# A hybrid attention layer on eight cores: new order of the work and the loads, and a search step without a per-row value

**Profile.** The page is one execution under the profiler, slowest core; times in us unless marked ns, Lnnn a source line. Parts: engine busy times, 40 slices in busy tenths (PEclk is TensorE's granted clock), DMA queues, the critical chain, the costliest instruction groups (busy, mean ns, idle before and its releaser), DMA issues.

```text
span 253.3 us, 5071 instructions; the slowest of 8 cores (249.3 to 253.3 us)
## 1 busy us (share of the span) xinstructions
PE 234.7 (93%) x1796; PEld 208.0 (82%) x1796; DVE 196.2 (77%) x395; ACT 157.1 (62%) x488; POOL 131.6 (52%) x162
## 2 busy tenths in 40 slices
PE   8749999799999999999999999999798799999995
PEld 3539999798788898989999999998575677668985
DVE  0596787922676897998999999999999999898232
ACT  4459595563746528766969699465995448657020
POOL 2133384715008315987642379663089976898400
PEclk9999999999999999999999999999889979999999
DMA  6999409427000296047064550399920001800002
GB/s 156 302 330 328 142 1 211 132 91 166 1 0 3 84 257 160 0 128 206 2 168 166 152 183 5 78 214 214 363 103 5 0 0 38 213 4 1 3 0 83
DMA packets 16555, 29.70 MB, mean 117 GB/s; under 512 B 1169, under 2 KB 13329, under 8 KB 15506
## 3 DMA queue, kind: packets, MB, share of 16 engines
q1 hardware_dynamic: 16528, 29.38, 41.8%
q10 hardware_dynamic: 2, 0.00, 0.0%
HBM read 28.86 MB, written 0.52 MB: 116 GB/s over the span
## 4 chain that ended last, share of the span: by engine, by line
PE 39%; DVE 33%; DMA 14%; ACT 7%; issue 5%; SPq 1%; POOL 0%; DVEq 0%; ACTq 0%; POOLq 0%
PE ps L1281 10%; DVE selmask L1053 10%; DMA w_raw<-in_w_chunks 10%; PE ps L1277 9%; DMA x_in<-in_x 4%; DVE w_low L1011 4%; PE ps L1399 3%; PE ps L1449 3%; PE ps L1461 3%; PE ps L1321 3%; PE ps L1240 2%; ACT attention L973 2%; PE ps L1434 2%; PE ps L1406 2%; DVE topk_state L1074 2%
## 5 line engine op out<-in xcount | busy, mean ns | idle before, releaser
L703 POOL TENSOR_TENSOR w_low<-w_raw,w_high 128x512 fp32r<-128x512 f32 x36 | 51.8, 1440 | 34.6 <-ACT w_high L782 32.1
L1281 PE MATMUL ps<-w_high,ht_parts 128*128 128x256 f32 (+1 forms) x384 | 51.5, 288 | 0.0
L1281 PEld LDWEIGHTS ps<-w_high,ht_parts 128*128 128x128 f32 x384 | 48.1, 196 | 0.3
L1053 DVE TENSOR_SCALAR_CACHE_REDUCE selmask<-score,topk_state 128x1024 bf16<-128x1024 f32 x33 | 44.0, 1334 | 1.0
L769 ACT ACTIVATE junk<-ps 128x64 bf16<-128x64 f32 (+2 forms) x74 | 16.8, 246 | 18.7 <-PE ps L1281 18.7
L1281 PE MATMUL ps<-w_low,ht_parts 128*128 128x256 f32 (+1 forms) x192 | 26.4, 280 | 0.0
L670 POOL TENSOR_SCALAR ssq<-ssq 128x1 f32<-128x1 f32 (+2 forms) x24 | 6.9, 289 | 36.1 <-ACT va L803 18.5
L1281 PEld LDWEIGHTS ps<-w_low,ht_parts 128*128 128x128 f32 x192 | 24.3, 192 | 0.0
L782 ACT ACTIVATE w_high<-w_raw 128x2048 fp32r<-128x2048 f32 x10 | 19.4, 1938 | 4.4 <-DMA w_raw<-in_w_chunks 4.4
L671 POOL TENSOR_TENSOR ssq<-ssq,minus_half 128x1 f32<-128x1 f32 (+2 forms) x24 | 20.7, 861 | 2.5
L1281 PE MATMUL ps<-w_high,hq_parts 128*128 128x256 f32 (+1 forms) x160 | 21.9, 289 | 0.0
(11 more groups left out here) (193 smaller groups left out, 545.2 us busy)
## 6 DMA issues: line engine op xcount, KB each, us to landing
w_raw<-in_w_chunks SPq DMA_DIRECT2D x16, 1024.0 KB, 7.9
x_in<-in_x SPq DMA_DIRECT2D x8, 512.0 KB, 12.8
attention<-in_lines SPq DMA_DIRECT2D x8, 256.0 KB, 7.2
w<-in_w_cmp SPq DMA_DIRECT2D x1, 1024.0 KB, 6.1
wo_raw<-in_w_chunks SPq DMA_DIRECT2D x1, 1024.0 KB, 7.7
w_raw<-in_w_narrow SPq DMA_DIRECT2D x1, 896.0 KB, 9.9
attention<-in_lines SPq DMA_DIRECT2D x4, 192.0 KB, 7.1
x_in<-in_xq SPq DMA_DIRECT2D x1, 512.0 KB, 10.4
```

Of the source, the lines that this page charges most:

```text
L703: nc.gpsimd.tensor_tensor(lo.bitcast(F32R), raw, hi, ALU.subtract).then_inc(s_wlo_pool, 1)
L1053: link(nc.vector.tensor_scalar(selmask[:, :], score, at, start, op, ALU.add, accum_out=into))
L1281: last = mm(bank[:, 0:w.shape[1]], h.bitcast(F32R), w, start=begin, stop=end)
```

**Old kernel.**

| | before |
|---|---|
| median of 3 runs | 254.8 us (254.34 to 256.54) |
| profiled execution: its time, and its span on the slowest core | 255.09 us, 253.3 us |
| spans of the cores | 249.3 to 253.3 us |
| TensorE (PE) busy | 234.7 us, 93% |
| VectorE (DVE) busy | 196.2 us, 77% |
| ScalarE (ACT) busy | 157.1 us, 62% |
| GpSimd (POOL) busy | 131.6 us, 52% |
| chain of waits | PE 39%, DVE 33%, DMA 14%, ACT 7% |

**Computes.**

```python
h = rms_norm(x, norm_g[l])
proj = h @ w_in[l]
(q_a, c_kv, q_idx, k_idx, w_idx, z_a,
 q_b, k_cmp, v_cmp, k_slc, v_slc, k_win, v_win, g_b, z_b) = jnp.split(proj, PROJ_SPLITS, axis=-1)
...
dots = jnp.einsum('bqhd,bsd->bqhs', qi, k_idx).astype(jnp.float32) * IDX_SCALE
score = jnp.einsum('bqh,bqhs->bqs', wi, jax.nn.relu(dots))
score = jnp.where((s_pos[None, :] <= t[:, None])[None], score, NEG_INF)
_, sel = lax.top_k(score, k_top)
...
o = gb[..., 0:1] * o_c + gb[..., 1:2] * o_s + gb[..., 2:3] * o_w
...
y = jnp.concatenate([o_a * jax.nn.silu(z_a), o_b * jax.nn.silu(z_b)], axis=-1)
x = x + y @ w_out[l]
```

**Patch.**

`ORDER` and `ATTENTION` have new orders, in which some parts, copies and scalings are done by another engine. The loads stand in a list `LOADS` with an order of its own. GpSimd's root for a unit has an event of its own (`rt`). A search round forms its next trial value from two tensors and a constant. The diff, without most lines of the two orders:

```diff
 ORDER = """
-scale.0 root.0 scale.1 high.dve.SM low.dve.SM.0 sq.0 spread root.1 sq.1 root.2 x.0 sq.2 scale.2 x.1 low.dve.SM.1 sq.3
-scale.3 x.2 root.3 high.act.QI0 sq.4 sq.5 scale.4 gains root.4 root.5 sm.0 x.3 sm.1 scale.5 x.4 norm.sm.0
-low.dve.QI0.0 root.6 sm.2 sq.6 tr.sm.0 norm.sm.1 scale.6 low.dve.QI0.1 high.act.QI1 x.5 sm.3 low.dve.QI1.0 sq.7
...
-bit.26 ks.0 up.0 high.dve.QA0 high.act.QB1 bit.25 low.pool.QB1.0 norm.ks.0 low.pool.QB1.1 qb.0 low.pool.QB1.2 ks.1
-norm.up.0 low.pool.QB1.3 cmp up.1 low.pool.QA0.0 bit.24 low.pool.QA0.1 add bit.23 bit.22 norm.ks.1 bit.21
-low.pool.QA0.2 tr.ks.0 bit.20 bit.19 up.2 ks.2 gate.0 low.pool.QA0.3 cmpout rows.qb.0 norm.up.1 norm.ks.2 qb.1 bit.18
...
+scale.0 spread root.0 root.1 scale.1 sq.0 sq.1 x.0 scale.2 sq.2 xv.1 high.act.SM root.2 sq.3 low.dve.SM.0 sq.4
+low.dve.SM.1 scale.3 gains root.3 root.4 scale.4 sq.5 x.2 rt.sm.0 rt.sm.1 sm.0 sm.1 x.3 scale.5 high.act.QI0 norm.sm.0
+low.dve.QI0.0 norm.sm.1 low.dve.QI0.1 sq.6 xv.4 sm.2 root.5 high.dve.QI1 scale.6 root.6 x.5 rt.sm.2 qi.0 low.dve.QI1.0
...
+low.pool.QB1.1 bit.28 ks.1 low.pool.QB1.2 low.pool.QB1.3 bit.27 rt.up.1 high.act.QA0 bit.26 cmp rt.up.2 norm.up.0 up.1
+bit.25 tr.ks.0 bit.24 bit.23 up.2 low.dve.QA0.0 bit.22 low.dve.QA0.1 norm.ks.1 bit.21 norm.up.1 bit.20 add tr.up.0
...
 """
 
+LOADS = """
+x.0 eye x.1 x.2 c.SM x.3 small x.4 x.5 c.QI0 x.8 x.6 c.QI1 x.7 c.KC causal cmp_small c.QB0 c.KS cmp_weights c.QB1
+c.QA0 c.QA1 c.Z0 c.Z1 c.KW c.Z2 c.Z3 strip.c strip.w strip.a strip.b c.O0 c.O1 c.O2 c.O3 x_res
+"""
+
 ATTENTION = """
-qk.0 qk.1 qk.2 high.act.O0 dscale.0 qk.3 dscale.1 dscale.2 qk.4 low.pool.O0.0 qk.5 t.0 dscale.3 qk.6 t.1 low.pool.O0.1
-pscale.4 qk.7 pscale.5 low.pool.O0.2 pv.0 select.1 t.2 t.3 pv.1 qk.8 low.pool.O0.3 pscale.7 qk.9 tv.4 pv.2 pv.3
...
+qk.0 qk.1 pscale.0 qk.2 pscale.1 high.act.O0 qk.3 pscale.2 qk.4 qk.5 low.pool.O0.0 tv.0 dscale.3 qk.6 t.1 qk.7
+low.pool.O0.1 low.pool.O0.2 pscale.4 t.2 pscale.5 pv.0 low.pool.O0.3 low.pool.O1.0 select.1 t.3 qk.8 dscale.6 pv.1 t.4
...
 """
...
-                load_x(0)
-                sp.dma_start(eye, c_line).then_inc(s_eye, 16)
-                load_x(1)
-                load_chunk(CH_SM)
-                sp.dma_start(o_small[:, :], small).then_inc(s_small, 16)
-                for n in range(2, 4):
-                    load_x(n)
-                load_chunk(CH_QI0)
...
+                for what, n in loads:
+                    if what == "x":
+                        load_x(n)
+                    elif what == "chunk":
+                        load_chunk(n)
...
-                if unit[0] == "ks":
-                    return
...
-                elif what == "unit":
-                    if units[n] in norm_no:
-                        root_unit(units[n])
+                elif what == "root":
+                    root_unit(n)
...
+                    if m == 0:
+                        pool.wait_ge(s_acc, NH)
+                        pool.wait_ge(s_tp, turn_of["compress", 0] + 2)
...
                 if bit:
-                    link(nc.vector.tensor_scalar(cur, cur, drop, 1 << (bit - 1), ALU.bitwise_xor, ALU.bitwise_or))
+                    link(nc.vector.scalar_tensor_tensor(out=cur, in0=drop, scalar=1 << (bit - 1), in1=cur, op0=ALU.bitwise_or,
+                                                        op1=ALU.bitwise_xor))
                 else:
-                    link(nc.vector.tensor_scalar(cur, cur, drop, None, ALU.bitwise_xor))
+                    link(nc.vector.tensor_tensor(cur, cur, drop, ALU.bitwise_xor))
```

More of the change, by code:

```diff
@@ L144, in lay_out_small @@
             "lines": np.ascontiguousarray(lines)}
-EVENTS = {"sq": "square_x", "root": "root_x", "scale": "scale_x", "x": "x", "norm": "norm", "tr": "tr", "out": "out",
+EVENTS = {"sq": "square_x", "root": "root_x", "scale": "scale_x", "x": "x", "norm": "norm", "rt": "root", "warm": "warm", "tr": "tr", "out": "out",
           "rest": "rest", "high": "high", "low": "low", "score": "score", "bit": "bit", "gate": "gate", "search": "search",
@@ L168 @@
 ORDER = """
-scale.0 root.0 scale.1 high.dve.SM low.dve.SM.0 sq.0 spread root.1 sq.1 root.2 x.0 sq.2 scale.2 x.1 low.dve.SM.1 sq.3
-scale.3 x.2 root.3 high.act.QI0 sq.4 sq.5 scale.4 gains root.4 root.5 sm.0 x.3 sm.1 scale.5 x.4 norm.sm.0
-low.dve.QI0.0 root.6 sm.2 sq.6 tr.sm.0 norm.sm.1 scale.6 low.dve.QI0.1 high.act.QI1 x.5 sm.3 low.dve.QI1.0 sq.7
-norm.sm.2 qi.0 root.7 xv.6 norm.sm.3 scale.7 sq.8 tr.sm.1 low.dve.QI1.1 root.8 high.dve.KC tr.qi.0 scale.8 sm.4 sm.5
-x.7 norm.sm.4 qi.1 norm.sm.5 tr.sm.3 tr.sm.2 x.8 low.pool.KC.0 low.pool.KC.1 sm.6 sigmoid norm.sm.6 sm.7 tr.sm.5
@@ L174 @@
-tr.sm.6 norm.sm.7 low.pool.KC.2 low.pool.KC.3 tr.qi.1 tr.sm.4 kc.0 tr.sm.7 rest.kc.0 score.0 score.1 score.2 score.3
-high.dve.KS kc.1 out.kc.0 low.dve.KS.0 score.4 high.act.QB0 pos score.5 kc.2 low.dve.KS.1 out.kc.1 score.6 out.kc.2
-low.pool.QB0.0 score.7 search out.kc.3 bit.30 low.pool.QB0.1 low.pool.QB0.2 low.pool.QB0.3 bit.29 bit.28 kc.3 bit.27
-bit.26 ks.0 up.0 high.dve.QA0 high.act.QB1 bit.25 low.pool.QB1.0 norm.ks.0 low.pool.QB1.1 qb.0 low.pool.QB1.2 ks.1
-norm.up.0 low.pool.QB1.3 cmp up.1 low.pool.QA0.0 bit.24 low.pool.QA0.1 add bit.23 bit.22 norm.ks.1 bit.21
@@ new lines @@
+low.dve.SM.1 scale.3 gains root.3 root.4 scale.4 sq.5 x.2 rt.sm.0 rt.sm.1 sm.0 sm.1 x.3 scale.5 high.act.QI0 norm.sm.0
+low.dve.QI0.0 norm.sm.1 low.dve.QI0.1 sq.6 xv.4 sm.2 root.5 high.dve.QI1 scale.6 root.6 x.5 rt.sm.2 qi.0 low.dve.QI1.0
+sq.7 tr.sm.0 tr.sm.1 rt.sm.3 sm.3 x.6 low.dve.QI1.1 sq.8 root.7 norm.sm.2 sm.4 norm.sm.3 scale.7 sigmoid tr.sm.2
+rt.sm.4 sm.5 root.8 scale.8 norm.sm.4 x.7 rt.sm.5 qi.1 xv.8 high.act.KC norm.sm.5 tr.sm.4 sm.6 norm.sm.6 sm.7
+low.pool.KC.0 pos tr.qi.1 rt.sm.6 tr.sm.5 norm.sm.7 tr.sm.3 kc.0 low.pool.KC.1 tr.sm.6 tr.qi.0 tr.sm.7 rest.kc.0
@@ new lines @@
+score.0 score.1 score.2 high.dve.KS rt.sm.7 low.pool.KC.2 score.3 kc.1 low.dve.KS.0 score.4 score.5 out.kc.0 kc.2
+out.kc.1 low.pool.KC.3 low.dve.KS.1 score.6 score.7 low.pool.QB0.0 kc.3 qb.0 low.pool.QB0.1 out.kc.2 search
+low.pool.QB0.2 low.pool.QB0.3 out.kc.3 rt.up.0 ks.0 bit.30 up.0 bit.29 norm.ks.0 high.act.QB1 low.pool.QB1.0
+low.pool.QB1.1 bit.28 ks.1 low.pool.QB1.2 low.pool.QB1.3 bit.27 rt.up.1 high.act.QA0 bit.26 cmp rt.up.2 norm.up.0 up.1
+bit.25 tr.ks.0 bit.24 bit.23 up.2 low.dve.QA0.0 bit.22 low.dve.QA0.1 norm.ks.1 bit.21 norm.up.1 bit.20 add tr.up.0
@@ new lines @@
+bit.19 ks.2 gate.0 cmpout norm.ks.2 rows.qb.0 rt.up.3 bit.18 norm.up.2 high.dve.QA1 qb.1 qa.0 rt.up.4 up.3 ks.3
+low.dve.QA1.0 low.dve.QA1.1 tr.qb.0 tr.up.1 tr.ks.1 norm.ks.3 high.dve.Z0 norm.up.3 up.4 ks.4 qa.1 low.dve.Z0.0 bit.17
+tr.up.2 low.dve.Z0.1 tr.ks.2 rt.up.5 tr.kc.0 bit.16 bit.15 tr.up.3 low.dve.Z1.0 norm.ks.4 norm.up.4 ks.5 up.5
+low.dve.Z1.1 high.act.Z1 norm.ks.5 bit.14 norm.up.5 tr.ks.3 z.0 ks.6 bit.13 tr.ks.5 up.6 tr.ks.4 tr.up.4 low.dve.KW.0
+rows.qb.1 z.1 norm.ks.6 high.act.KW norm.up.6 ks.7 rt.up.6 low.dve.KW.1 tr.qb.1 rows.qa.0 tr.up.5 tr.up.6 up.7 bit.12
@@ new lines @@
+rt.up.7 low.pool.Z2.0 rows.qa.1 kw.0 rt.kw.0 tr.ks.6 norm.ks.7 bit.11 bit.10 kw.1 norm.up.7 bit.9 norm.kw.0 bit.8
+rt.kw.1 low.pool.Z2.1 kw.2 bit.7 rt.kw.2 bit.6 tr.up.7 low.pool.Z2.2 bit.5 rt.kw.3 tr.ks.7 high.act.Z3 norm.kw.1
+low.pool.Z2.3 kw.3 tr.kw.0 norm.kw.2 tr.qa.1 rt.kw.4 bit.4 rt.kw.5 low.pool.Z3.0 kw.4 kw.5 norm.kw.3 bit.3 norm.kw.4
+bit.2 rt.kw.6 bit.1 kw.6 kw.7 rt.kw.7 tr.kw.2 norm.kw.5 tr.kw.1 bit.0 low.pool.Z3.1 norm.kw.6 tr.kw.3 norm.kw.7
+tr.qa.0 z.2 low.pool.Z3.2 tr.kw.7 z.3 tr.z.0 select.0 low.pool.Z3.3 tr.kw.6 tr.kw.4 tr.kw.5 tr.z.1
@@ L189 @@
+"""
+LOADS = """
+x.0 eye x.1 x.2 c.SM x.3 small x.4 x.5 c.QI0 x.8 x.6 c.QI1 x.7 c.KC causal cmp_small c.QB0 c.KS cmp_weights c.QB1
+c.QA0 c.QA1 c.Z0 c.Z1 c.KW c.Z2 c.Z3 strip.c strip.w strip.a strip.b c.O0 c.O1 c.O2 c.O3 x_res
 """
 ATTENTION = """
-qk.0 qk.1 qk.2 high.act.O0 dscale.0 qk.3 dscale.1 dscale.2 qk.4 low.pool.O0.0 qk.5 t.0 dscale.3 qk.6 t.1 low.pool.O0.1
-pscale.4 qk.7 pscale.5 low.pool.O0.2 pv.0 select.1 t.2 t.3 pv.1 qk.8 low.pool.O0.3 pscale.7 qk.9 tv.4 pv.2 pv.3
-low.pool.O1.0 t.5 t.6 pv.4 dscale.8 low.pool.O1.1 dscale.6 qk.10 select.2 t.7 select.3 t.8 low.pool.O1.2 low.pool.O1.3
@@ L195 @@
[L195 to L199, removed]
@@ L200 @@
-low.pool.O3.3 qk.29 pv.21 dscale.27 t.25 t.26 pv.22 dscale.26 y.1 pv.23 pv.24 pscale.28 pv.25 t.27 t.28 qk.30 qk.31
-pscale.30 tv.29 ylow.1 pv.26 pscale.31 pv.27 pv.28 pscale.29 outb.0 outb.1 t.30 pv.29 t.31 t.32 pv.30 y.0 pv.31 pv.32
-ylow.0
-"""
+qk.0 qk.1 pscale.0 qk.2 pscale.1 high.act.O0 qk.3 pscale.2 qk.4 qk.5 low.pool.O0.0 tv.0 dscale.3 qk.6 t.1 qk.7
+low.pool.O0.1 low.pool.O0.2 pscale.4 t.2 pscale.5 pv.0 low.pool.O0.3 low.pool.O1.0 select.1 t.3 qk.8 dscale.6 pv.1 t.4
+t.5 select.2 pscale.7 low.pool.O1.1 pv.2 pv.3 qk.9 low.pool.O1.2 t.6 dscale.8 pv.4 t.7 qk.10 pv.5 t.8 t.9
@@ new lines @@
+low.pool.O1.3 t.10 select.3 dscale.9 select.4 qk.11 pv.6 pv.7 qk.12 pv.8 qk.13 t.11 pscale.10 select.5 pv.9 t.12
```

(50 more changed lines are left out.)

**Effect.** The edit cost 3.9% of the run time.

| | before | changed |
|---|---|---|
| median | 255.67 us (254.34 to 256.90, 4 runs) | 265.86 us (264.98 to 280.17, 4 runs) |
| median without the run of 280.17 us | 255.67 us | 265.25 us (264.98 to 266.46, 3 runs) |
| ratio to before, also without it | | 1.0388, 95% interval 1.0301 to 1.0475 |
| profiled execution: its time, its span | 255.09 us, 253.3 us | 265.25 us, 263.5 us |
| spans of the cores | 249.3 to 253.3 us | 257.8 to 263.5 us |

The kernel became slower by 3.9%, where 251.8 us was forecast.

What follows compares the result with a forecast made beforehand. Where the change acts, TensorE and VectorE were taken as both full from 145 to 178 us, so time could come only from TensorE's holes. 254.8 - 0.7 (placing) - 1.3 (start) - 1.0 (attention's start) = 251.8 us, range 247.5 to 255.2 us.

Steps and rivals of the forecast that it cites:

- the search's term: Search on VectorE: trial value at 153 instead of 214 ns gives back 31 x 61 ns, 1.9 us; at 214 ns nothing.
- a low part (that of chunk QA0): Search stage: both low halves of chunk QA0 move to VectorE, an estimated 2.5 us for two of 1,024 columns.
- VectorE's load up to 178 us stays about level: Up to 178 us: the search's 1.9 us given back on VectorE stand against 2.5 us of low halves moved there.
- 0.7 us for better placing: Up to 178 us: with VectorE's load about level, better placing of its work was counted as 0.7 us gained.
- The start, 1.3 us: Start: 1.3 us counted of TensorE's 3.53 us wait for token tile 2's scaling before the transposes at 17.37 us.
- the second token tile's earlier load: Start: token tile 2 loaded ahead of the narrow chunk, so its square, root and scaling run earlier.
- The attention's start, 1.0 us: Attention's start: first three scalings move from VectorE to GpSimd, part returning as more copies on VectorE; 1.0 us gained.
- The way to be slower that was named: Search's end: extra low part delays VectorE, key copies queue, TensorE waits, first logits late; 257.5 us; slower by over 1%: 0.11.

**Why the prediction was wrong.**

**Main cause.** The new form of the search's trial value costs time. It was put into the kernel before by itself, and that kernel took 261.33 us against 256.22 us, 1.8% more (1.3 to 2.3%). It reads two tensors from SBUF; when GpSimd is in one of its subtractions of 128x512, the one-column operation of 0.16 us ends only with that subtraction, up to 1.30 us long. With the old form put back in the changed kernel, the cores with a granted clock of over 0.95 had a median span of 256.5 us (twelve cores) instead of 261.0 us. **Second cause, about as large:** the new order put the compression's add step (ScalarE's table load of 1.28 us and two GELUs) behind two normalisations that waited for GpSimd's root (a power, for their scale), which itself stood behind four subtractions. TensorE waited 3.0 us for it at 103.6 us, and then worked at a granted clock of 0.50, the lower level (1.2 GHz), from 108 to 114 us. Moving that one step took the kernel from 265.25 to 259.58 us.

**The step that failed first: the search's term.** The prediction let the search give back 1.9 us of VectorE, set against 2.5 us for a low part (that of chunk QA0) moved there, and took 214 ns, the old form's price, as the most that the new form could cost ("at 214 ns nothing is saved"). The usual price was right, 159 ns; but 5 of 30 took 0.86 to 1.30 us in the changed kernel, 4.8 us more, so VectorE lost 3.1 us net where 1.9 were to be gained. The price of an operation alone was no bound, because a second engine decides it. Of such operations on SBUF, the Trainium skill (SBUF — State Buffer, section "SBUF: two separate sides") says that VectorE and GpSimd share a pair of ports under an exclusive lock: a VectorE operation with two SBUF inputs needs it against a GpSimd operation that reads SBUF, and whichever starts first has it for its whole instruction, while the other is blocked. By that rule, the trace agrees for the wide subtractions: 158.58 + 1.30 on VectorE ends within 0.02 us of 158.56 + 1.30 on GpSimd. It does not for GpSimd's narrow powers of 128x4: in the kernel before with the new form alone, a one-column operation of VectorE took 0.16 us in the midst of one of 1.01 us.

**"VectorE's load up to 178 us stays about level", and 0.7 us for better placing.** The load did stay level (31.40 of 33 us against 31.27); the placing was worse. The prediction read the new order as engine shares and never followed one engine through its list. The add step and the wait of 4.1 us for the load of chunk QA1 stand in no sum of busy times; that wait was gone when the add step was moved. Where VectorE came late, at 175.7 us, TensorE stood for 4.3 us and then ran at 0.50 again.

**The start, 1.3 us.** Right in direction, too small, and not by the step that was named, the second token tile's earlier load: the search began at 85.8 us instead of 89.1 (medians of the cores), 3.3 us sooner, but that tile's square came only 0.4 us earlier (13.50 for 13.87 us, on the slowest cores) and its transposes as much (17.00 for 17.37 us). On the slowest core what followed was faster as well, with transposes in 1.09 instead of 1.97 us; on core 5 they took 1.97 us in the changed kernel too, and the search began at the same 85.8 us, so this is not where the gain lies. Part of it is a wait of TensorE for a part of a token tile, 1.45 us at 49.65 us of the kernel before, which five of its eight cores have and the changed kernel has not. The rest was not traced, and TensorE itself was only some 1.5 us ahead. That the term's sign came out was in part luck.

**The attention's start, 1.0 us.** It shortened the attention on half of the cores (73.1 us from the first logits), and not on the slowest (76.0 against 76.4 us), which sets the time: nothing.

**The way to be slower that was named** was VectorE's lateness, key copies behind it, TensorE waiting, late logits: this is what the trace shows at 175.7 us. But it was put down to the low part of QA0 and priced at 257.5 us. That part took what was estimated, two times 1.23 us, and some 8 us behind it VectorE stood idle for 4.1 us for a load, so up to there those 2.5 us cost nothing. What happened behind the lateness cost more: after the wait came the clock. The range ended at 255.2 us, 10 us short.

**What stays open.** With form and step both undone, the kernel takes 257.74 us, 0.8% above before (0.4 to 1.2%). From the search's start to the first logits it takes 5.2 us more than before. Some 1.8 us of these are no loss but work of TensorE that the earlier search did not bring forward; TensorE's waits in that stretch add up to 3.3 us (1.0 for `ka`, 0.9 for `kc_raw`, 0.8 for `kw`, 0.6 for parts of a chunk) against 1.8 us on the slowest core before. Which of the moved parts makes them was not tried, and what remains has no cause yet. VectorE's wait of 5.2 us early in the search was tried: without it one run took 263.30 us, where the changed kernel took 264.98 to 266.46 us, so it is worth some 2 us.

**What to carry to other kernels.**

Before a VectorE operation is given a second SBUF tensor, ask what GpSimd runs beside it: an operation of 0.16 us paid up to 1.30 us, so 55 ns saved thirty times became a loss of 1.8%. Look at the maximum of a group, not only at its median or mean. A new static order is checked by following every engine through its list at the waits of the trace, since one step behind the wrong neighbour (here a table load behind two normalisations) cost 6 us, through a wait, a lower clock and a load that started late.

**What was not expected of the hardware.**

- A one-column operation of VectorE with two SBUF tensors takes 0.16 us, or, when it starts behind one of them, until the end of GpSimd's subtraction of 128x512 (0.37 to 1.21 us in eight cases of the kernel with the new form alone), once until the end of its product of 128x256 (0.52 us) and once of its cast of 128x512 (0.42 us). GpSimd's powers of 128x4 and 128x2 did not hold it.
- A per-row value adds 61 ns to a one-column operation of VectorE (214 against 153 ns), a second tensor 6 ns (159), if nothing else is on the way.
- Gaps of 3.0 and 4.3 us on TensorE were each followed, on the slowest core, by some 6 us at a granted clock of 0.50, in which sixteen matmuls of 256 columns took 3.76 us instead of 2.16 us: the lower clock cost an estimated 3 us each time (half of those 6), about as much as the gap.
